# Narrow weight columns from ScalarE's queue, an opening by token tile, and moved steps in the last block of a three-layer transformer kernel

## The edit

- The seven loads of narrow columns move from GpSimd's queue, where they waited for the first two pieces of weights, to ScalarE's, behind its third unit.
- The second token tile is loaded behind the first piece of weights, and turned by TensorE after the first tile's products with the two first units; ScalarE and VectorE make its operand behind two units.
- In the second block the four Silus of each convolution block are done together, between the reading of `z0` and `z1`; the decays of the scan are spread (`decays`) in the middle of the next product, with the job list's slots to match.
- In the last experts' stage ScalarE takes the first copies of gathered tokens (`packed`) ahead of the gates, and there the exponential of the two chosen logits behind them; the first of these holds for all three.
- After the last experts `x` is turned ahead of the embedding's product, and ScalarE makes `x` after one unit instead of two.
- Between the blocks VectorE's one unit of weights moves behind the norms, and 20 fillers instead of 16 are run.

```diff
@@ -31,7 +31,7 @@
 AHEAD = 2
 LATE = 3
 TAIL = 3
-FILLERS = (8, 16, 0)
+FILLERS = (8, 20, 0)
 SLOTS = 4
 NEG = -1.0e30
 
@@ -216,8 +216,8 @@
     columns = {"q": O_Q2, "k": O_K2, "v": O_V2} | {f"xb{b}": O_XB2 + 512 * b for b in range(XB_BLOCKS)}
     columns |= {f"{g}{b}": c0 + 512 * b for g, c0 in (("z", O_Z2), ("ga", O_GA2), ("gb", O_GB2)) for b in range(2)}
     between = {"q": ("dtT", "dt"), "v": ("s0",), "xb0": ("pT0", "s1"), "xb1": ("oT0", "pT1", "s2"), "xb2": ("oT1", "pT2", "s3"),
-               "z0": ("oT2", "pT3", "cs"), "z1": ("oT3", "csT", "cb", "xs0", "xs1"), "ga0": ("csb0",), "ga1": ("y0", "csb1"),
-               "gb0": ("y1", "csb2"), "gb1": ("y2", "csb3")}
+               "z0": ("oT2", "pT3", "cs"), "z1": ("oT3", "csT", "cb", "xs0", "xs1"), "ga0": ("csb0",), "ga1": ("csb1", "y0"),
+               "gb0": ("csb2", "y1"), "gb1": ("csb3", "y2")}
     for name, c0 in columns.items():
         jobs = ("a", "b") if name[0] in "qkx" else ("",)
         plan_dense([cols(w, c0, j) for j in range(2)], *[f"2.{name}{ab}" for ab in jobs])
@@ -228,7 +228,7 @@
         plan_job(*[f"2.{small}" for small in between.get(name, ())])
     plan_dense([rows(a["w_out_a_2"][0], j) for j in range(2)], "2.ya0", "2.ya1")
     plan_job("2.y3")
-    products, turns_in = slots_of("2.ya0", "2.ya1"), slots_of("2.csb3", "2.y3")
+    products, turns_in = slots_of("2.ya0", "2.ya1"), slots_of("2.y2", "2.y3")
     plan_in(turns_in, "2.uT0", "2.uT1")
     plan_dense([rows(a["w_out_b_2"][0], j) for j in range(4)], "2.yb0", "2.yb1", slots=products)
     plan_in(turns_in, "2.mT0", "2.mT1")
@@ -584,9 +584,10 @@
 
         @block.sync
         def _(sp):
-            for t in range(TT):
-                sp.dma_start(x[:, t, :], a["x"][0, t * P:t * P + P, :]).then_inc(x_loaded[t], 16)
+            sp.dma_start(x[:, 0, :], a["x"][0, 0:P, :]).then_inc(x_loaded[0], 16)
             for n, (src, m) in enumerate(stream):
+                if n == 1:
+                    sp.dma_start(x[:, 1, :], a["x"][0, P:2 * P, :]).then_inc(x_loaded[1], 16)
                 if raw_behind[n] >= 0:
                     wait_emptied(sp, raw_behind[n])
                 if n in lent_first:
@@ -623,14 +624,8 @@
             chain.link(nc.gpsimd.iota(slot_no[:], [[1, OWN]], base=1, channel_multiplier=0, allow_small_or_imprecise_dtypes=True))
             chain.link(nc.gpsimd.memset(exponent[:], -0.5))
             nc.gpsimd.memset(st[:], 0.0).then_inc(S["consts_ready"], 1)
-            with nc.allow_non_contiguous_dma(reason="narrow weight columns, loaded once"):
-                for i in range(2):
-                    pool.wait_ge(loaded[i], 16)
-                for w, k0, k, dst in ([(a["w_in"][l], O_A, RANK, nar_cols(nar_raw, N_A[l], RANK)) for l in range(DEPTH)]
-                                      + [(a["w_router"], 0, NE, router_w[:, :, 0:NE]), (a["w_in_2"][0], O_DT2, SH, nar_cols(nar_raw, N_DT, SH)),
-                                         (a["w_re_2"][0], 0, NE, router_w[:, :, NE:2 * NE]), (a["w_rg_2"][0], 0, 4, router_w[:, :, 2 * NE:2 * NE + 4])]):
-                    src = w.rearrange("(c p) n -> p c n", p=P)[:, :, k0:k0 + k]
-                    pool.dma_start(dst, src).then_inc(S["narrow_loaded"], 16)
+            for i in range(2):
+                pool.wait_ge(loaded[i], 16)
             def load_small():
                 nconv = CONV * CB
                 pool.dma_start(rows_raw[0:nconv], a["conv_w_2"][0].rearrange("k (b p) -> (k b) p", p=P)).then_inc(S["rows_loaded"], 16)
@@ -1185,14 +1180,9 @@
             for l in range(DEPTH):
                 L = f"{l}."
 
-                if l == 0:
-                    for t in range(TT):
-                        pe.wait_ge(x_loaded[t], 16)
-                        turn_tiles(x[:, t:t + 1, :], (L + f"xT{t}",))
-                else:
-                    turn_tiles(x[:, 0:1, :], (L + "xT0",), S["normed"], TT * (3 * l - 1))
-                second = (lambda: turn_tiles(x[:, 1:2, :], (L + "xT1",), S["normed"], TT * (3 * l - 1) + 1)) if l else None
-                dense_cols(L + "qk", head=(L + "xT0", L + "xT1"), between=second)
+                x_is_in = [(x_loaded[t], 15) if l == 0 else (S["normed"], TT * (3 * l - 1) + t) for t in range(TT)]
+                turn_tiles(x[:, 0:1, :], (L + "xT0",), *x_is_in[0])
+                dense_cols(L + "qk", head=(L + "xT0", L + "xT1"), between=lambda: turn_tiles(x[:, 1:2, :], (L + "xT1",), *x_is_in[1]))
                 if l == 0:
                     pe.wait_ge(S["consts_ready"], 1)
                     pe.wait_ge(S["narrow_ready"], 1)
@@ -1427,9 +1417,8 @@
             pe.wait_ge(S["p_loaded"], 16)
             turn(p_tok, "2.pT", PLE)
             for k, name in enumerate(("2.ga1", "2.gb0", "2.gb1")):
-                dense_cols(name)
+                dense_cols(name, after_two=lambda: decays(k + 1))
                 scanned(k)
-                decays(k + 1)
             operand_ready(*[f"2.oT{k}" for k in range(AH // 2)])
             dense_rows(("2.ya0", "2.ya1"), 2, AUX, after_two=lambda: scanned(3))
             turn_tiles(zs, ("2.uT0", "2.uT1"), S["normed"], TT * (3 * DEPTH + 1))
@@ -1442,8 +1431,8 @@
             places("2.pos", DEPTH)
             experts(DEPTH, hint)
             operand_ready("2.pT")
+            turn_tiles(x, ("2.x2T0", "2.x2T1"), S["moe_added"])
             dense_rows(("2.pp0", "2.pp1"), 1, (p_high, p_low))
-            turn_tiles(x, ("2.x2T0", "2.x2T1"), S["moe_added"])
             operand_ready("2.x2T0", "2.x2T1")
             dense_rows(("2.pg0", "2.pg1"), 4, tail=True, half_made=S["half_filled"])
             assert n == N_UNITS
@@ -1470,6 +1459,15 @@
                         A(split_unit(n)[0], raw_unit(n), ACT.Copy).then_inc(high_ready, 1)
                         n += 1
 
+            def load_narrow():
+
+                with nc.allow_non_contiguous_dma(reason="narrow weight columns, loaded once"):
+                    for w, k0, k, dst in ([(a["w_in"][l], O_A, RANK, nar_cols(nar_raw, N_A[l], RANK)) for l in range(DEPTH)]
+                                          + [(a["w_router"], 0, NE, router_w[:, :, 0:NE]), (a["w_in_2"][0], O_DT2, SH, nar_cols(nar_raw, N_DT, SH)),
+                                             (a["w_re_2"][0], 0, NE, router_w[:, :, NE:2 * NE]), (a["w_rg_2"][0], 0, 4, router_w[:, :, 2 * NE:2 * NE + 4])]):
+                        src = w.rearrange("(c p) n -> p c n", p=P)[:, :, k0:k0 + k]
+                        act.dma_start(dst, src).then_inc(S["narrow_loaded"], 16)
+
             def turned_high(dst, names, width=4):
 
                 for k, name in enumerate(names):
@@ -1514,13 +1512,16 @@
                 for k, scale in enumerate((1.0, 0.0, 1.0)):
                     at_k = (P + 2 * NE) * k
                     A(turner[:, at_k:at_k + P], ident[:], ACT.Copy, scale=scale)
+                for g in range(GROUPS):
+                    packed(m, 0, g, ps[:, g, :])
+                if m == DEPTH:
+                    act.wait_ge(S["arg_ready"], 1)
+                    A(probs, probs, ACT.Exp).then_inc(S["arg_exp"], 1)
                 act.wait_ge(S["gates_ready"], m + 1)
                 for t in range(TT):
                     at_t = (P + 2 * NE) * t + P
                     i = A(turner[:, at_t:at_t + NE], gates[:, t, :], ACT.Copy)
                 i.then_inc(gates_high[m], 1)
-                for g in range(GROUPS):
-                    packed(m, 0, g, ps[:, g, :])
                 act.wait_ge(S["routed"], m + 1)
                 first = n, chain.n
                 with act.If(act.value_load(crowded[0:1, 0:1], min_val=0, max_val=1) == 0):
@@ -1585,11 +1586,12 @@
                     places_turned(e)
                 output(NE - 2)
                 output(NE - 1)
-                split(AHEAD)
+                split(1 if m == DEPTH else AHEAD)
                 if m == DEPTH:
                     for t, s in enumerate(SUM_SLOTS):
                         act.wait_ge(sums_done[m], t + 1)
                         A(x[:, t, :], flat(ps[:, 2 * s:2 * s + 2, :]), ACT.Copy).then_inc(S["moe_added"], 1)
+                    split(AHEAD - 1)
                 else:
                     second_of_sums(m, flat(ps[:, 2 * SUM_SLOTS[1]:2 * SUM_SLOTS[1] + 2, :]), sums_done[m])
                 split(SPLIT - LATE - AHEAD)
@@ -1620,8 +1622,12 @@
             for l in range(DEPTH):
                 L = f"{l}."
                 if l == 0:
-                    tiles_high(act_high, (L + "xT0", L + "xT1"))
-                split(SPLIT if l == 0 else LATE)
+                    tiles_high(act_high, (L + "xT0",))
+                    split(2)
+                    tiles_high(act_high, (L + "xT1",), 1)
+                    split(1)
+                    load_narrow()
+                split(SPLIT - 3 if l == 0 else LATE)
                 split(3)
                 if l == 0:
                     act.wait_ge(S["narrow_loaded"], 16 * (DEPTH + 4))
@@ -1750,16 +1756,16 @@
                     act.wait_ge(S["conv_done"], b - 1)
```

(12 more changed lines are left out.)

## The program it belongs to

```python
D_MODEL, SEQ, DEPTH, N_EXPERTS, TOP_K, D_EXPERT = 1024, 256, 2, 16, 2, 512    # batch 1, all fp32

def first_block(x, mem, w_in, w_a2, ..., ln_g, ln_b):          # DEPTH = 2 layers
    for l in range(DEPTH):
        q, k, v, r, a_low, u, v_sgu = split_proj(x @ w_in[l])  # a_low: 16 narrow columns
        y_gla = gla_group(q, k, v, r, a_low, w_a2[l], b_a[l], gla_norm_g[l])   # decayed linear attention
        y_sgu = sgu_group(u, v_sgu, w_s[l], b_s[l], sgu_ln_g[l], sgu_ln_b[l])
        x = layer_norm(DN_ALPHA * x + concat([y_gla, y_sgu]) @ w_out[l], ...)
        x = layer_norm(DN_ALPHA * x + mem_xattn(x, mem, wq_x[l], wk_x[l], wv_x[l], wo_x[l]), ...)
        x = layer_norm(DN_ALPHA * x + grouped_moe(x, w_router, b_router, w_gate[l], w_up[l], w_down[l]), ...)
    return x

def second_block(x, p, ...):                                   # one layer
    h = rms_norm(x, mix_norm_g)
    proj = h @ w_in                                            # q, k, v, z, xbc, 16 columns dt, two gates
    y_a = moba_attention(q, k, v) @ w_out_a
    y_b = ssd_mixer(z, xbc, dt_raw, conv_w, conv_b, ...) @ w_out_b   # silu(conv(xbc)), a scan with decays
    x = x + (gate_a * y_a + gate_b * y_b) @ w_out
    x = x + hier_moe(rms_norm(x, ffn_norm_g), ...)             # 16 experts, top 2
    x = x + sigmoid(x @ w_ple_gate) * (p @ w_ple_proj)         # the embedding's gate and product
    return rms_norm(x, final_norm_g)
```

## The kernel as it stood

| | |
|---|---|
| median of 3 runs | 1446.82 us (1443.25 to 1447.17) |
| the profiled execution's own time | 1447.49 us |
| its span in the profile | 1445.8 us |
| TensorE matmul busy | 1383.8 us, 96% |
| TensorE weight load, VectorE, ScalarE, GpSimd busy | 70%, 41%, 34%, 4% |
| granted TensorE clock, mean | 0.983 |

### Profiler output for the unedited kernel

How to read it: one execution, slowest core, us unless ns; L and a number is a source line. 1 busy time by engine, 2 the same in 40 slices (tenths; PEclk the granted TensorE clock), 3 DMA queues, 4 the chain that set the end, 5 groups by cost and what they waited for, 6 DMA issues and landing times.

```text
span 1445.8 us, 21087 instructions
## 1 busy us (share of the span) xinstructions
PE 1383.8 (96%) x8985; PEld 1008.7 (70%) x8985; DVE 596.8 (41%) x1004; ACT 490.4 (34%) x692; POOL 55.6 (4%) x95
## 2 busy tenths in 40 slices
PE   5999999999998999999999999899999999999996
PEld 4788977655654788987655554788787776565555
DVE  4586535111114585645211111657766661111125
ACT  4554444111113644443211111466564431111123
POOL 5000000000001000000000000100000000000000
PEclk8999999999999999999999999999998999999998
DMA  9646458999999655628999999753443559999990
GB/s 329 236 147 202 147 199 322 421 420 421 422 420 400 238 171 176 204 87 337 373 420 421 421 420 412 258 174 118 135 157 117 226 235 422 420 421 421 420 373 30
DMA packets 90803, 422.64 MB, mean 292 GB/s; under 512 B 7068, under 2 KB 7232, under 8 KB 53840
## 3 DMA queue, kind: packets, MB, share of 16 engines
q1 hardware_dynamic: 86528, 407.92, 72.2%
q0 software_dynamic: 4176, 13.30, 2.6%
HBM read 420.15 MB, written 1.05 MB: 291 GB/s over the span
## 4 chain that ended last, share of the span: by engine, by line
PE 89%; DVE 4%; ACT 3%; issue 2%; DMA 1%; POOL 1%; SPq 0%; DVEq 0%; POOLq 0%; ACTq 0%
PE ps L1079 23%; PE ps L1114 11%; PE ps L749 5%; PE ps L754 5%; PE ps L750 5%; PE ps L799 4%; PE ps L865 4%; PE ps L804 4%; PE ps L800 4%; PE ps L1126 4%; PE ps L872 4%; PE ps L866 4%; PE ps L996 3%; PE ps L912 1%; PE ps L1093 1%
## 5 line engine op out<-in xcount | busy, mean ns | idle before, releaser
L1829 DVE TENSOR_TENSOR raw_low<-raw,w_high 128x1024 fp32r<-128x1024 f32 x198 | 237.9, 1222 | 167.1 <-ACT w_high L1470 166.5
L1470 ACT ACTIVATE w_high<-raw 128x1024 fp32r<-128x1024 f32 x198 | 206.7, 1057 | 253.6 <-PE ps L754 110.8
L1577 ACT ACTIVATE out_high<-ps,stats 128x512 fp32r<-128x512 f32 x48 | 33.0, 687 | 305.2 <-PE ps L1114 305.2
L749 PE MATMUL ps<-w_high,act_high 128*128 128x512 f32 x272 | 109.8, 404 | 8.4 <-DVE raw_low L1829 3.6
L2154 DVE TENSOR_TENSOR hid<-silu_g,ps 128x256 f32<-128x256 f32 x48 | 29.3, 611 | 210.2 <-PE ps L1079 210.2
L1114 PE MATMUL ps<-raw,hT 128*64 128x512 f32 x488 | 110.3, 592 | 0.0
L750 PE MATMUL ps<-raw_low,act_high 128*128 128x512 f32 x272 | 107.7, 396 | 0.0
L2163 DVE SCALAR_TENSOR_TENSOR out_low<-ps,stats,out_high 128x512 fp32r<-128x512 f32 x48 | 36.1, 752 | 167.6 <-ACT out_high L1577 167.6
L754 PE MATMUL ps<-w_high,act_low 128*128 128x512 f32 x272 | 104.7, 393 | 0.0
L865 PE MATMUL ps<-act_high,w_high 128*128 128x256 f32 x288 | 82.6, 289 | 5.7 <-issue 3.4
L866 PE MATMUL ps<-act_high,raw_low 128*128 128x256 f32 x288 | 82.1, 287 | 0.0
(11 more groups left out here) (417 smaller groups left out, 2546.2 us busy)
## 6 DMA issues: line engine op xcount, KB each, us to landing
raw<-in_w_down SPq DMA_DIRECT2D x64, 1024.0 KB, 20.4
raw<-in_w_in SPq DMA_DIRECT2D x44, 1024.0 KB, 14.1
raw<-in_w_up SPq DMA_DIRECT2D x43, 1024.0 KB, 15.1
raw<-in_w_gate SPq DMA_DIRECT2D x40, 1024.0 KB, 19.4
work<-in_w_gate SPq DMA_DIRECT2D x26, 1024.0 KB, 16.4
w_lent<-in_w_gate SPq DMA_DIRECT2D x25, 1024.0 KB, 18.9
work<-in_w_up SPq DMA_DIRECT2D x19, 1024.0 KB, 19.2
w_lent<-in_w_up SPq DMA_DIRECT2D x16, 1024.0 KB, 15.0
```

The costliest lines, as they stand in the source:

```text
L749: pe.matmul(bank[:, t, :], xh, wh, start=(k == 0), stop=False)
L1470: A(split_unit(n)[0], raw_unit(n), ACT.Copy).then_inc(high_ready, 1)
L1829: V.tensor_tensor(split_unit(n)[1], raw_unit(n), split_unit(n)[0].bitcast(F32), ALU.subtract).then_inc(low_ready, 1)
```

## Expected

TensorE was taken as the bound (96% busy). Opening 3.5 us, end 3.5, packed tokens 1, between the blocks 1 and second block 0.5 sum to 9.5 us, so 1437 us, range 1431 to 1444.

## Timing with the edit

Change in run time: +0.82%.

The changed kernel takes 1457.2 us (median of four runs, 1456.51 to 1460.87) against 1446.92 us before: the ratio is 1.0082, 95% interval 1.0059 to 1.0106, so it is slower by about 10 us. The change moves six narrow loads (two layers' rank columns and four others); the text and the prediction above count one too many.

What follows compares the result with a forecast made beforehand.

Steps and rivals of the forecast that it cites:

- the narrow columns would come 3 us earlier from the other queue: At the opening, on ScalarE's queue, the narrow columns come some 3 us earlier; the rest of that wait stays.
- The strongest way to the other side: Opening: issuing seven tiny loads holds ScalarE 16 us, fourth unit some 10 us late, 1449 us; chance of slower 0.06.
- The opening by token tile: At the opening, the second tile behind the first piece of weights lets the products begin about 1 us earlier.
- The end: After the last experts, turning `x` first lets the embedding's product cover copies and splits: 3.5 us.
- Between the blocks: Between the two blocks, one unit of weights less there saves 1 us.
- The packed tokens: In the last experts' stage, TensorE's wait of 1.5 us for the first packed tokens mostly goes: 1 us.
- its small term of 0.5 us: In the second block, fewer switches between Silu and Exp free ScalarE, which isn't the bound: 0.5 us.

## Looking back

### Why the prediction was wrong

**The cause of the loss.** The change made the kernel 10.3 us slower (1457.2 against 1446.9 us) because the six loads of narrow weight columns were issued from ScalarE's queue, where they held ScalarE and came late. With these loads alone put back on GpSimd's queue the kernel took 1436.2 us, and the kernel before with only these loads moved took 1472.8 us. Issuing them took ScalarE from 15.5 to 45.1 us; the fourth unit of split weights stands behind them in its list, and TensorE waited 24.3 us for it.

**The step that failed: the narrow columns would come 3 us earlier from the other queue.** I took the lateness of the columns for a matter of when they are issued, and put nothing into the sum for issuing them or for the packets that they become. They are tiny pieces, 1024 rows of 64 bytes and less. On GpSimd's queue the six are 192 packets (its 4176 packets fell to 3984), for each load and engine one of 64 rows and one of 4 bytes at the end, and each load landed some 6.5 us after its issue; on ScalarE's they are 6240, one for each row and one at the end, or 65 for each of 16 DMA engines and load. With only the two rank loads there, ScalarE was held for just 1.1 us, but they landed 11.4 and 23.9 us after issue, TensorE waited 15.2 us for them instead of 4.9, and the kernel took 1447.5 us. So the loss has two forms: late data, with any of them on that queue (11.3 us with two), and a held engine from the third load on. They don't add up: with all six there the columns had landed before ScalarE, behind its six late units, came to them, and TensorE waited 0.7 us for them.

**Why these packets are slow.** With SyncE's stream of weights stopped while they ran, the same six loads on ScalarE's queue held it 11.9 us instead of 29.6, so most of the hold is contention with the weights. The Trainium skill, on its page "DMA: Bandwidth & Descriptors" (Queues, rings and completion order), says that each DMA engine takes turns between the queues packet by packet. The trace's records of single packets agree. With only the two rank loads on ScalarE's queue, the 1040 packets of the first ran from 18.5 to 25.5 us, and beside them SyncE's queue moved 1057, nearly all of 2 KB; the 1040 of the second ran from there to 38.8 us, beside 1063 of SyncE's and 1005 of GpSimd's, more than half of these of 4 KB. So a narrow packet let one packet of each other busy queue go by: 7.0 us for the 65 turns of a load beside one such queue, 13.3 us beside two. Before the run with the weights stopped I had estimated 12.6 us from packets of 4.7 KB (407.92 MB / 86528, the mean of the whole kernel) on SyncE's queue alone; that it came near the 12 us a load was luck, since the weights of this stretch travel in packets of 2 KB and GpSimd's other loads had a part. The same page, under Issuing engine by pattern, calls the queues of SyncE and ScalarE generally faster than GpSimd's; for these pieces, beside a stream of weights, the trace shows the reverse, 12 us a load against 6.5.

The hold looks like the same slowness, seen from the issuing side. In the changed kernel the third issue ended at 31.4 us, when the first load's packets were nearly through (33.5 us), and with the weights stopped at 20.0 us against 20.8, as if the queue took two such loads and little more. How much it takes wasn't tried.

**The strongest way to the other side** was named, with the right mechanism, but at 0.06 and too small: 16 us of hold and 1449 us, from the time that SyncE's queue was held by pieces of 1 MB. It was 29.6 us for six loads, and 21 us of the kernel's time. A piece was the wrong measure: those on SyncE's queue are 16 times as large as a narrow one, and yet held it for less time each (23.42 us for ten).

**The opening by token tile** was to let the products begin about 1 us earlier, and was counted together with the 3 us for the narrow columns as 3.5. The products began 1.8 us earlier (10.03 against 11.85 us), but the second tile's transposes and a new wait of 1.1 us for its copy stand in the middle, and with the narrow columns on GpSimd's queue the product behind them began at 36.56 us instead of 36.96: 0.4 us, since the narrow columns still ended the wait.

**The end: right, and under-sized.** I counted 3.5 us for turning `x` ahead of the embedding's product. The move gave 6.4 us, from the last expert's last product to the end: the wait of 4.0 us is gone and so is the slow stretch, where the granted clock had fallen to 0.50, or 1.2 GHz, within that wait and stayed there for 5 us behind it; after, it is 1.00 through both products. I had taken off 1.5 us for a new wait on the sums' copies and more for a slow stretch that might move; the new wait was 1.0 us and took the place of one of 0.8 us for weights, and the slow stretch didn't move. Its price was set too low as well: some 13 matmuls at 0.43 instead of 0.23 us are 2.6 us, not 2.

**Between the blocks: right in direction, under-sized.** I counted 1 us for the unit of weights that moved. With the narrow loads on GpSimd's queue the kernel is 0.6 us ahead of before where the fillers begin (902.47 against 903.02 us) and 4.6 us ahead at the second block's first product (916.33 against 920.89 us), so this stretch gave 4.0 us. The wait ahead of the first tile's transposes fell from 3.3 to 0.4 us, and these ran in 1.06 us instead of 1.94 (start us, us, what, [idle before]; before, and with the narrow loads on GpSimd's queue):

```profile
913.47 1.94 PE L912 MATMUL ps<-ident,work 128*128 128x128 f32 x8 [3.28 <-DVE work L1947]
```

```profile
911.77 1.06 PE L913 MATMUL ps<-ident,work 128*128 128x128 f32 x8 [0.40 <-DVE work L1948]
```

The granted clock, 0.55 from 913.5 to 920 us before, is 1.00 in this stretch now: again a wait and the slow stretch behind it went together. How much is the moved unit and how much the fillers wasn't tried.

**The packed tokens: the wait went, the time didn't come.** TensorE's wait of 1.5 us is gone, but the last expert's last product comes no earlier for it: with the narrow loads on GpSimd's queue it is 4.25 us ahead of before, as it was at the transposes ahead of the block's output product, 4.26 us. New waits of 0.6, 0.2 and 0.4 us stand in that stage, the first two for the last experts' weights: the stream of weights, which moves 418 GB/s at the end of this stage before the change too, seems to set its length. That it does was not tried.

**The second block: even, as its small term of 0.5 us has it, but not quiet.** Without the Silus between the blocks of the convolution, waits of 3.4 and 2.1 us are gone, and a new wait of 5.0 us stands ahead of the scan's sources, where twelve Silus run in a row. Putting the Silus back, with the narrow loads on GpSimd's queue, gave 1436.3 us beside 1436.2. The whole block gave nothing: the lead over the kernel before is 4.56 us at its first product and 4.26 us ahead of its output product.

All the terms but the queue's are thus 10.5 us by measurement (1446.7 to 1436.2 us), where I had forecast 9.5 for the whole, some 2.5 of it from the queue. Nearly all of it came from two places, 4.0 us between the blocks and 6.4 us at the end.

### What to carry to other kernels

A DMA has two prices, the time until its data land and the time in which its issue holds the engine; look in the timeline for the issues of each queue, and count packets, and the queues that are busy beside them, and not bytes, before you move narrow loads to the queue of an engine that computes. If an engine must issue such loads, put them behind the work that others wait for, and don't run them beside a saturated stream; whether either would do was not tried here. A wait that is removed pays twice where the clock had fallen in it, and paid nothing in the stage where, it seems, a stream of weights sets the length.

### What the runs showed of the hardware that I had not expected

- The same six narrow loads are 192 packets on GpSimd's queue, where a packet of data holds 64 rows (4 KB for rows of 64 bytes), and 6240 on ScalarE's, where each row is one.
- Beside a narrow load of 1040 packets on ScalarE's queue, SyncE's moved 1057 and 1063 packets of weights with two loads there: one for one, though a packet of weights has 2 KB and a narrow one 64 bytes.
- ScalarE's queue took two loads of 1024 rows in 1.1 us, in four runs; the third then held the engine 14.75 and 11.49 us beside the weights, and 4.56 us with the weights held.
- A wait of 5.0 us ahead of the scan's sources slows what comes behind it too. Its sixteen transposes took 3.47 us where they had taken 1.91, at a granted clock of 0.55 in that stretch against 1.00 before, so the lower of the two levels, 1.2 GHz, for most of it:

```profile
1034.60:1038.20 3.60, 3.60 (x19) 3.58 (x18) 1.57 (x2) 0.00 (x0) 0.00 (x0) 0.55 0.00 0
```

The window is of the run with the narrow loads on GpSimd's queue, its columns as above.
